# Thirty-eight projection tiles taken in pairs of seven block products

### What is the reference?

```python
xn = rmsnorm(x, g_in)
h = xn @ w_in                       # (tokens x 1024) @ (1024 x 5648): the input projection
dq, dk, dv, dg, gq, gk, gv, gg, ga, mg = jnp.split(h, split_points, axis=-1)
# A: softmax(q1 k1) - lambda * softmax(q2 k2) weights v, block-causal in chunks of 64; rmsnorm; * silu(dg)
# B: S_t = diag(alpha_t) S_{t-1} + k_t^T v_t, o_t = q_t S_t, alpha from ga; rmsnorm; * silu(gg)
g_a, g_b = jnp.split(jax.nn.sigmoid(mg), 2, axis=-1)
mixed = g_a * (oa @ w_branch_a) + g_b * (ob @ w_branch_b)
y = rmsnorm(x + mixed @ w_out, norm_final_g)   # also returned: new keys, values and states
```

### Which lines change?

The first seven tiles stay as they were. The other 38 are put in pairs of two neighbouring tiles. For a pair, the inner dimension is cut in two halves (rows 1 and 2 of x, four blocks each), and of the three token thirds two (T1, T2) are computed by seven block products of weight sums and token differences and sums instead of eight; the last third (T3) is computed by four plain ones. That makes eleven blocks of twelve products for a pair (four inner blocks by three products) where it was six units of twenty-four. GpSimd makes four weight sums for each pair; ScalarE and VectorE split eight half blocks (four weights as they are, four sums) in hi and lo, in four half slots that are used in turn. The token differences and the sum are made once, beside the first tiles; one of them passes through DRAM, and takes the place of a part of x after the first tiles. Outputs are built up in the two banks: some are read out in the middle of a sum (raw copies into the output's place by ScalarE), VectorE adds three blocks into places written before, and functions such as tanh are applied afterwards ("post"). The order of the tiles changes: the first head's attention tiles come after the recurrence, twelve merge-gate tiles come beside it.

```diff
-        "gla1": heads(0)[0:3] + mg(6, 9),
-        "third": mg(9, 10),
-        "att": [("dg", 0)] + heads(1) + mg(10, 11) + heads(2) + mg(11, 12) + heads(3) + mg(12, 16),
+        "gla1": mg(6, 12),
+        "third": heads(0),
+        "att": heads(1) + heads(2) + mg(12, 14) + heads(3) + mg(14, 16),
...
+NSTD = 7
+KH = KD_ // 2
+BLOCKS = 11
+UNIT_OF = {1: 0, 3: 1, 4: 2, 5: 3, 6: 4, 7: 5, 8: 6, 9: 7, 10: 8}
+PARTS = 8
+PART_OF = (0, 1, 2, 0, 3, 4, 1, 5, 6, 3, 7)
+PLACE_OF = (0, 1, 2, 3, 2, 0, 2, 1)
+USED_BY = (7, 8, 9, 10, 2, 3, 5, 6)
+PARTS_AT = {0: (3,), 3: (4,), 4: (5,), 6: (6,), 7: (7,), 8: (8,), 9: (9,), 10: (10,)}
+SUMS_AT = {0: (0, 1), 1: (2,), 4: (3,)}
...
+    def block(p, x):
+        n = BLOCKS * p + x
+        for i in SUMS_AT.get(x, ()):
+            stages.append(("sum", p, i))
+        for i in PARTS_AT.get(x, ()) if n else (2, 3):
+            q, i = divmod(PARTS * p + i, PARTS)
+            if q < PAIRS:
+                stages.append(("part", q, i))
+        if x == 5:
+            stages.append(("rawfree", p))
...
+        stages.append(("block", p, x))
+        if later:
+            stages.append(later.pop(0))
+        if x in UNIT_OF:
+            stages.append(("out", p, x))
+        if x >= 9:
+            t = pair_tile(p, 10 - x)
+            if tiles[t][0] in POSTED:
+                stages.append(("post", t))
+            finished(t)
...
+        def block_bank(x):
+            return PJ[(3 * NSTD + (x > 0 and x % 2 == 0)) % 2][:, 0:TH]
...
+        def moving(x):
+            if x in (7, 8, 9):
+                return (XD[0], (SUMH, SUML), XD[1])[x - 7]
+            d, cols = {0: (0, T3), 1: (1, T3), 2: (0, T3), 4: (1, T3), 3: (0, T1), 5: (0, T2), 6: (1, T1), 10: (1, T2)}[x]
+            return XH[:, KH * d:KH * (d + 1), cols], XL[:, KH * d:KH * (d + 1), cols]
...
+                elif kind == "block":          # TensorE
+                    p, x = st[1], st[2]
+                    n = BLOCKS * p + x
+                    i = PART_OF[x]
+                    if x in (0, 2):
+                        pe.wait_ge(s_uout, pair_unit(p, 0) - 1 + x // 2)
+                    elif x not in (1, 4):
+                        pe.wait_ge(s_uout, pair_unit(p, UNIT_OF[x - 2]) + 1)
...
+                    pe.wait_ge(s_plo, PARTS * p + i + 1)
+                    wh, wl = block_parts(p, i)
+                    xh, xl = moving(x)
+                    for k in range(KH):
+                        last = three(block_bank(x), wh[:, k, :], wl[:, k, :], xh[:, k, :], xl[:, k, :],
+                                     x in (0, 2, 3, 6, 8) and k == 0, x not in (0, 2) and k == KH - 1, x in (5, 7, 9, 10))
+                    last.then_inc(s_blk, 1)
...
+                elif kind == "part":           # ScalarE; VectorE then subtracts hi from the source
+                    p, i = st[1], st[2]
+                    if i >= 4:
+                        act.wait_ge(s_sum, 4 * p + (2, 3, 1, 4)[i - 4])
+                    else:
+                        raw_ready(act, pair_tile(p, i // 2))
+                    if p or i >= 4:
+                        act.wait_ge(s_blk, BLOCKS * (p - (i < 4)) + USED_BY[i] + 1)
...
+                    nc.scalar.activation(block_parts(p, i)[0], block_source(p, i), ACT.Copy).then_inc(s_phi, 1)
...
+                elif st[0] == "sum":           # GpSimd
+                    p, i = st[1], st[2]
+                    A11, A12, A21, A22 = (raw_block(p, f, d) for f in range(2) for d in range(2))
+                    if i == 0:
...
+                        nc.gpsimd.tensor_tensor(WS[:, 0, :, :], A21, A22, ALU.add).then_inc(s_sum, 1)
+                    elif i == 1:
...
+                        nc.gpsimd.tensor_tensor(WS[:, 1, :, :], WS[:, 0, :, :], A11, ALU.subtract).then_inc(s_sum, 1)
+                    elif i == 2:
+                        pool.wait_ge(s_plo, PARTS * p + 3)
+                        nc.gpsimd.tensor_tensor(A21, A21, A11, ALU.subtract).then_inc(s_sum, 1)
+                    else:
+                        pool.wait_ge(s_plo, PARTS * p + 5)
+                        nc.gpsimd.tensor_tensor(WS[:, 1, :, :], A12, WS[:, 1, :, :], ALU.subtract).then_inc(s_sum, 1)
...
+                elif kind == "out" and st[2] in (6, 8, 10):   # VectorE; the other six are ScalarE's copies
+                    p, x = st[1], st[2]
+                    dst = raw_output(pair_tile(p, 1 if x == 8 else 0))[:, T1 if x == 6 else T2]
+                    dve.wait_ge(s_blk, BLOCKS * p + x + 1)
+                    dve.wait_ge(s_uout, pair_unit(p, UNIT_OF[x]))
+                    nc.vector.tensor_tensor(dst, block_bank(x), dst, ALU.add).then_inc(s_uout, 1)
...
+                elif kind == "rawfree":        # SyncE: both weight tiles of the next pair
+                    p = st[1]
+                    ahead = 0 if p + 1 < PAIRS else 1
+                    for f in (ahead, 1 - ahead):
+                        sp.wait_ge(s_sum, 4 * (p + 1))
+                        if pair_tile(p + 1, f) % 2 == pair_tile(p, 1) % 2:
+                            sp.wait_ge(s_plo, PARTS * p + 6)
+                        load_w(pair_tile(p + 1, f))
...
+    fill = shares(part["att"] + b_units[:last], [(100 - load(s)) * (1.05 if s < 3 * NTT else 1) for s in range(STEPS)])
```

More of the change, by code:

```diff
@@ L149, in unit @@
             return
+        if kind == "pair":
+            block(i, th)
+            return
         t = at[kind, i]
         if th == 0:
[L152 to L158, removed]
+            if t < NSTD - 1:
+                stages.append(("split", t + 1))
+            else:
+                stages.append(("rawload", t + 2))
+        if t == NSTD - 1 and th == 2:
+            stages.extend([("tload",), ("part", 0, 0), ("part", 0, 1)])
+        stages.append(("unit", t, th, 0))
         if later:
@@ L162, in unit, with finished @@
         if th == 2:
[L163 to L176, removed]
+            finished(t)
+    def finished(t):
+        kind = tiles[t][0]
+        if kind in ("gg", "dg"):
+            stages.append(("silu", t))
+        elif kind in ("gv", "dv", "dk"):
+            later.extend(("tokens", t, q) for q in range(3))
+        elif kind == "mg":
+            stages.append(("mgout", t))
+            if t == len(tiles) - 1:
+                stages.append(("gate", 1))
+            elif t == len(tiles) - 2:
+                stages.append(("gate", 0))
+    def block(p, x):
[8 more added lines that the diff above has]
+            stages.append(("rawfree", p))
+        if n == BLOCKS * PAIRS - 1:
+            stages.append(("split", len(tiles)))
+        stages.append(("block", p, x))
[7 more added lines that the diff above has]
+                stages.append(("post", t))
+            finished(t)
+        if p == PAIRS - 1 and x in (6, 8, 10):
+            stages.append(("bsplit", BORDER[x // 2 - 3]))
+    PAIRS = (len(tiles) - NSTD) // 2
+    part = {}
+    for name, v in phases().items():
+        if name != "first":
+            part[name] = [("pair", (at[kind] - NSTD) // 2, x) for kind in v[0::2] for x in range(BLOCKS)]
+        else:
+            part[name] = [(k, i, th) for k, i in v for th in range(3)]
     def shares(units, weights):
@@ L220, in stage_list @@
                 unit(*u)
-                if n == 0 and c + 1 < NTT:
+                if n == 1 and c + 1 < NTT:
                     stages.append(("gK", j, c + 1))
@@ L245, in step @@
             stages.append(("aV",) + two)
+            if two == (2, NTT - 1):
+                stages.append(("obload", 1))
         if one:
+            if one == (2, NTT - 1):
+                stages.append(("obload", 0))
             stages.append(("aX",) + one + (0,))
@@ L252, in step @@
             middle.append(("aC",) + now)
+        loaded = []
         for n, u in enumerate(units):
             unit(*u)
+            if n == 0 and u[0] == "pair" and len(units) > 1:
+                continue
             stages.extend(middle)
             middle.clear()
-            if n == 0 and now and now[1] == 1:
+            if n < 2 and not loaded and now and now[1] == 1:
+                loaded.append(s)
                 stages.append(("cache", now[0]))
@@ L272, in stage_list @@
     last = len(b_units) - sum(DRAIN)
[L273 to L278, removed]
+    fill = shares(part["att"] + b_units[:last], [(100 - load(s)) * (1.05 if s < 3 * NTT else 1) for s in range(STEPS)])
+    for h in range(1, H):
+        assert ("pair", (at["dk", h] - NSTD) // 2, BLOCKS - 1) in sum(fill[:NTT * h], [])
     for s in range(STEPS):
         h, i = divmod(s, NTT)
-        if s == NTT:
-            stages.append(("obload",))
         if i == 4 and h + 1 < H:
@@ L323, in hybrid_kernel @@
     ft_no = {t: n for n, t in enumerate(ft_tiles)}
-    silu_no = {t: n for n, t in enumerate([t for t in ft_tiles if tiles[t][0] in ("gg", "dg")])}
+    silu_no = {t: n for n, t in enumerate([st[1] for st in stages if st[0] == "silu"])}
     NFT = 2
@@ L450, in hybrid_kernel, with differences, branch_stage @@
```

(115 more changed lines are left out.)

247 lines of the change are left out of this document (166 added, 81 removed).

### Where does the old version spend its time?

The page is one execution under the profiler, slowest core; times in us unless marked ns, Lnnn a source line. Parts: engine busy times, 40 slices in busy tenths (PEclk is TensorE's granted clock), DMA queues, the critical chain, the costliest instruction groups (busy, mean ns, idle before and its releaser), DMA issues.

```text
span 928.0 us, 16661 instructions
## 1 busy us (share of the span) xinstructions
PE 904.6 (97%) x6664; PEld 832.6 (90%) x6664; DVE 475.1 (51%) x1103; ACT 362.1 (39%) x879; POOL 116.8 (13%) x210
## 2 busy tenths in 40 slices
PE   5999999999999999999999999999999999999997
PEld 4799999989999999999899989998998999988885
DVE  6523477741217776244563555445638775751224
ACT  6655344431335444134443344334425333430011
POOL 2001133310102332000000000000000002530000
PEclk9999999999999999999999999999999999999999
DMA  8021013122110213251132201221114235741222
GB/s 280 8 66 46 24 47 94 47 70 78 46 46 24 67 34 96 60 197 29 41 141 75 68 8 47 75 76 47 47 47 147 86 94 162 214 153 45 91 91 79
DMA packets 85903, 74.11 MB, mean 80 GB/s; under 512 B 4730, under 2 KB 78148, under 8 KB 85572
## 3 DMA queue, kind: packets, MB, share of 16 engines
q1 hardware_dynamic: 85828, 73.06, 25.5%
HBM read 53.32 MB, written 19.73 MB: 79 GB/s over the span
## 4 chain that ended last, share of the span: by engine, by line
PE 92%; DVE 2%; DMA 2%; issue 1%; ACT 1%; POOL 1%; SPq 0%; DVEq 0%; POOLq 0%; ACTq 0%
PE proj_bank L1444 20%; PE proj_bank L1446 19%; PE proj_bank L1445 19%; PE turn_bank L1704 4%; PE score_banks L1671 4%; PE score_banks L1444 4%; PE score_banks L1446 4%; PE score_banks L1445 4%; PE turn_bank L1688 2%; DMA w_raw<-in_w_out 2%; PE turn_bank L1560 1%; PE turn_bank L1619 1%; PE score_banks L1604 1%; PE turn_bank L1622 1%; DVE branch_out L1297 1%
## 5 line engine op out<-in xcount | busy, mean ns | idle before, releaser
L1444 PE MATMUL proj_bank<-x_hi,w_hi 128*128 128x352 f32 x1032 | 342.7, 332 | 0.0
L1446 PE MATMUL proj_bank<-x_hi,w_lo 128*128 128x352 f32 x1032 | 331.8, 322 | 0.0
L1445 PE MATMUL proj_bank<-x_lo,w_hi 128*128 128x352 f32 x1032 | 331.2, 321 | 0.0
L1444 PEld LDWEIGHTS proj_bank<-x_hi,w_hi 128*128 128x128 f32 x1032 | 194.1, 188 | 2.2 <-issue 0.4
L1445 PEld LDWEIGHTS proj_bank<-x_lo,w_hi 128*128 128x128 f32 x1032 | 194.5, 188 | 0.0
L1446 PEld LDWEIGHTS proj_bank<-x_hi,w_lo 128*128 128x128 f32 x1032 | 193.8, 188 | 0.0
L635 DVE TENSOR_TENSOR w_lo<-w_raw,w_hi 128x1024 fp32r<-128x1024 f32 x49 | 59.9, 1222 | 64.9 <-ACT w_hi L631 64.9
L1003 ACT ACTIVATE probs<-score_banks,softmax_stats 128x128 f32<-128x128 f32 (+8 forms) x72 | 51.2, 712 | 77.1 <-DVE softmax_stats L1351 61.2
L1058 POOL TENSOR_TENSOR decays<-log_decay 128x128 f32<-128x128 f32 (+1 forms) x122 | 47.2, 420 | 151.2 <-ACT log_decay L940 151.2
L1073 POOL TENSOR_TENSOR stats<-stats,minus_half 128x1 f32<-128x1 f32 (+1 forms) x36 | 19.7, 547 | 366.5 <-DVE stats L1384 366.5
L1348 DVE TENSOR_REDUCE softmax_stats<-score_banks 128x1 f32<-128x128 f32 (+8 forms) x72 | 51.6, 717 | 18.4 <-PE score_banks L1675 18.1
(11 more groups left out here) (196 smaller groups left out, 1424.3 us busy)
## 6 DMA issues: line engine op xcount, KB each, us to landing
w_raw<-in_w_in SPq DMA_DIRECT2D x44, 512.0 KB, 4.1
merge_tanh_scratch<-feature_stage SPq DMA_DIRECT2D x16, 528.0 KB, 3.1
feature_stage<-merge_tanh_scratch SPq DMA_DIRECT2D x10, 528.0 KB, 3.6
x_rows<-in_x_prompt SPq DMA_DIRECT2D x8, 512.0 KB, 6.6
w_raw<-in_w_out SPq DMA_DIRECT2D x8, 512.0 KB, 4.7
branch_out<-in_x_prompt SPq DMA_DIRECT2D x8, 512.0 KB, 3.6
out<-branch_out SPq DMA_DIRECT2D x8, 512.0 KB, 2.6
tokens_stage<-merge_tanh_scratch SPq DMA_DIRECT2D x6, 528.0 KB, 3.6
```

Of the source, the lines that this page charges most:

```text
L1444: nc.tensor.matmul(out, wh, xh, start=first, stop=False)
L1445: nc.tensor.matmul(out, wh, xl, start=False, stop=False)
L1446: return nc.tensor.matmul(out, wl, xh, start=False, stop=last)
```

### How long did it take before?

| what | before |
|---|---|
| time, median of 3 runs | 928.78 us (928.66 to 928.79) |
| the profiled execution's own time | 929.81 us |
| its span | 928.0 us |
| PE busy | 904.6 us (97%), 6664 products |
| PEld busy (weight loads, beside PE) | 832.6 us (90%) |
| DVE (VectorE) busy | 475.1 us (51%) |
| ACT (ScalarE) busy | 362.1 us (39%) |
| POOL (GpSimd) busy | 116.8 us (13%) |
| granted TensorE clock | 0.999 of full speed |
| chain that ended last | PE 92%, DVE 2%, DMA 2%, all others 1% or less each |

### What was predicted before the run?

TensorE was taken to set the kernel's end, with the other engines' added work off the path: 928.8 less 36.5 for removed products plus 5 for bank waits gave 897.3 us, predicted as 897, range 889 to 912.

### Did it help?

Change in run time: +4.0%.

| what | before | after |
|---|---|---|
| time, median | 928.78 us (928.66 to 929.39, 4 runs) | 966.20 us (964.82 to 968.17, 4 runs) |
| ratio, 95% interval | 1 | 1.0403 (1.0384 to 1.0422) |
| the profiled execution's own time, its span | 929.81, 928.0 us | 966.41, 964.6 us |
| granted TensorE clock, mean | 0.999 | 0.981 |

The page of the kernel after, in three parts: busy time of each engine, the granted clock in 40 slices, and the shares of the chain that ended last.

The account below looks back on a forecast made before the run.

Parts of the forecast that it names:

- The products taken away: In the projection on TensorE: 2,736 products removed, 2,508 put in, so 228 fewer at 0.16 us, 36.5 us off.
- Off the path as long as the parts come in time: Added work off TensorE, some 74 us on VectorE over nineteen pairs, fits beside 61.71 and 54.22 of 100 us busy.
- GpSimd's sums: Four sums of 512 columns a pair on GpSimd: at most 1.7 us each, under 7 us in a 21 us pair.
- The bank hand-over: On the path: a copy has one block, 1.9 us, where it had 3.8; 5 us allowed for occasional queue waits.
- The strongest way to slower: Copy also waits for row maximum; hand-over 2.2 us, some 140 of 209 blocks lose 0.35: 49 us, about 941; slower 0.10.

### Why was the prediction wrong?

**The outcome and its main cause.** The kernel became 37.4 us slower, 966.2 us against 928.8, though 228 products worth 36 us were gone. About 73 us were lost again. The main cause, about half of them, is VectorE beside the recurrence and the attention: it got more work of its own, and its instructions were held while GpSimd made the new weight sums. With both cut, the kernel took 930.3 us, 35.9 less, and beside the two recurrences VectorE's busy time went from 184.9 us back to 139.0 (137.0 in the kernel before). One cause is about as large as the other when cut alone: 26.5 us for the sums cut to 8 columns, 24.0 us for VectorE's splits and additions cut down. Together they give 14.6 us less than the two numbers added. Most of that is time which either cut gives back to TensorE's products: in the profiled executions TensorE was busy with the same 6,436 products for 891.6 us in the changed kernel, 877.2 with the sums cut, 881.5 with VectorE's work cut and 877.2 with both, so 10.1 us would be counted twice. The other half of the 73 us is the making of the token differences (11.5 us) and 26 us that stay open in part.

**The products taken away: right.** The prediction priced 228 products at 0.16 us. Between the two recurrences, where nothing but projection runs, 36 fewer products took the stretch from 72.0 to 67.3 us, 4.7 of the 5.7 that this price gives.

**"Off the path as long as the parts come in time": this step failed.** The prediction added some 74 us to VectorE, saw 62 of 100 us busy in a window of the recurrence, and concluded that it fits. The window begins some 20 us before the recurrence; in the two recurrences themselves VectorE was busy for 137.0 of 204 us, 67%. And the recurrence is a serial chain through VectorE: scores, decays, split, bank hand-over stand in one queue in order. In the trace after, the recurrence's output product waits for a branch_out (an output times its gate) that stands behind two splits (0.69 us each) and one addition (0.52 us) of the projection. That wait grew from 3.3 us in 16 times to 16.9, which is 13.6 of the 44 us lost beside the recurrences. Idle time of VectorE elsewhere in the window could not be used for it. Once the parts did come late: TensorE stood 5.0 us for the low halves of the first pair.

**GpSimd's sums were priced by their length alone.** At most 1.7 us each was predicted, 1.3 to 1.4 us was measured: the size was right and the cost was elsewhere. While GpSimd read two inputs in SBUF, VectorE instructions with two inputs in SBUF stood still. Of the 32 q_decayed (decays times queries in the recurrence), whose work is unchanged, the 15 that lay over a weight sum took 1.43 to 1.78 us, and all but one of the others 0.68 to 0.69; the mean went from 683 to 1,216 ns. In all, VectorE's instructions took 51 us longer than is usual for their kind. That the reads and not GpSimd's time are to blame was shown by putting fills of a constant in the sums' place: GpSimd was busy for 249.9 us in place of 234.6, but q_decayed fell to 760 ns, and the kernel took 942.2 us, 24.0 less. The Trainium skill states this rule in "SBUF — State Buffer", section "SBUF: two separate sides": VectorE and GpSimd share a pair of SBUF ports as an exclusive lock, the one that starts later is fully blocked for the other's whole instruction, and a VectorE instruction with two SBUF inputs is concerned only against a GpSimd one that reads SBUF. The traces agree on both halves, with a mean of 1,216 ns in the kernel with the sums and 760 in the one with fills.

**A term was left out: making the token differences.** Nothing was allowed for it. It stands before the first recurrence, where the chain to its first step runs over VectorE and ScalarE. The stretch grew from 106.4 to 117.5 us. TensorE's waits in it grew by some 7 us: 2.7 us for VectorE's k_decayed_to_end, 2.0 us for two copies by ScalarE, and 1.6 us more than before for x_rows (rows of x times their scale), of which one was held to 3.68 us over a GpSimd addition of 3.64. Cutting this work down took 11.5 us off (930.3 to 918.8) and brought the stretch to 107.6. What each of the three engines' shares in it costs was not measured apart.

**The bank hand-over was undersized, but is not the main cause.** 5 us were allowed. In the kernel after, TensorE waits 11 us for ScalarE's copies of a bank (5.3, 4.4 and 1.2 us by line) and 2 us for VectorE's additions, with 1.4 us the longest; 11 of these 13 us lie beside the recurrences. The strongest way to slower that the prediction named, 140 hand-overs that lose 0.35 us each, did not come: there are a few longer ones, at the steps of the recurrence where the copy stands in ScalarE's queue behind four exponentials that wait for GpSimd. Cutting ScalarE's splits as well, on top of all other cuts, gave 917.5 us where 918.8 had been measured without that cut, and the two intervals overlap.

**The clock made it dearer.** The prediction priced every product at 0.16 us. TensorE's granted clock was 0.96 and 0.94 beside the recurrences where it had been 1.00. About the end of waits of 2.2 to 5.0 us, five stretches there, 24 us in all, ran at 1.2 GHz, with 0.29 us a product in place of 0.16. By an estimate from these lengths they cost at most half, 12 of the 44 us lost there; the other 32 us are TensorE's longer idle time (35 us against 3). With both the sums and VectorE's work cut, the clock was 1.00 there again.

**What stays open.** With the work of VectorE, GpSimd and the token differences cut, the kernel took 918.8 us where 892.5 would be due. Of these 26 us, 20 are longer idle time of TensorE (43.2 us against 23.4 in the kernel before). Its waits for bank copies make up 11, most of the others are short waits for VectorE: 2.5 and 1.7 us for low halves of weights, and 3.1 us for branch_out in the attention, where it was 0.4. Why these remain was not traced to one cause. Whether later places for the copies in the list, or a third bank, would return it was not tried, nor the new order of the tiles by itself.

### What carries over to other kernels?

When work is taken from a saturated engine, price what the others get in the chain where it will stand, in order, and not as a share of a window: an engine that is 67% busy can already be the one that a recurrence runs through. Before two-input work is put on GpSimd, look for VectorE instructions with inputs in SBUF beside it, and count up to the whole GpSimd instruction as VectorE time there (here 104 us of sums held VectorE for 48). Replacing an operation by a fill of like duration tells contention for reads from time spent.

### What did the runs show of the hardware?

- A VectorE instruction that started during a GpSimd one with two SBUF inputs ended 0.55 us after it, in both cases followed here: q_decayed (usually 0.69) took 1.59 us beside a sum of 1.29, and an x_rows of 32 rows (0.73 with GpSimd's additions cut to 8 columns) took 3.68 us beside an addition of 3.64.
- Beside a GpSimd fill, which reads nothing, two-input instructions of VectorE kept their time: 689 ns for the splits, of which 42 lie over a fill. Instructions with one input in SBUF were still held by some: da_out_normed has a mean of 385 ns in the kernel with fills, against 347 before and 518 in the one with the sums.
- Some waits of TensorE cost twice: eight stretches of the changed kernel, some 34 us in all, were granted 1.2 GHz; in the kernel before only the end was. The same 6,436 products kept TensorE busy for 891.6 us there, and for 873.1 us in the run in which only the end was.
